# A two-deep ring of split weights, filled at the end of a unit's turn, in a diffusion backbone with experts

### What is the reference?

```python
def mixer(h_c, h_x, need_ctx, w_in, w_out, ...):
    u_x = h_x @ w_in                     # (256, 2048)
    u_c = h_c @ w_in if need_ctx else h_c @ w_in[:, :D_LRU]
    ...                                  # dwconv, gates, scans, GLU, 31-tap conv, layernorm
    return jnp.concatenate([lru, conf], axis=-1) @ w_out

def swiglu(h, w1, w3, w2):
    return (jax.nn.silu(h @ w1) * (h @ w3)) @ w2

for l in range(DEPTH):                   # DEPTH = 2
    m_x = jax.nn.silu(c) @ w_mod[l] + b_mod[l]
    m_c = jax.nn.silu(c_ctx) @ w_mod[l] + b_mod[l]
    ...
    o_c, o_x = mixer(modulate(rmsnorm(xc, ...)), modulate(rmsnorm(x, ...)), ...)
    ...
    y = swiglu(h, ffn_w1[j], ffn_w3[j], ffn_w2[j]) if l % 2 == 0 else moe_swiglu(...)
```

### What does the change do?

The hi/lo ring before the experts has two slots instead of three, so that `hi(u)` waits for TensorE to be through with the split unit two places earlier in the list of split units, no longer three. The calls `hi(u + 2)` and `lo(u + 2)` move from the start of turn u to its end, behind the work that follows the product of u. The raw ring stays at three. The eighth of the first modulation units no longer lies in a hi/lo slot. The expert stage keeps its five slots, and its buffers shift in memory.

```diff
-RING = 3
+RING, RING_W = 3, 2
...
-    wh = [sb(f"w_hi{s}", [P, UW], F32R)[0] for s in range(RING)]
-    wl = [sb(f"w_lo{s}", [P, UW], F32R)[0] for s in range(RING)]
+    wh = [sb(f"w_hi{s}", [P, UW], F32R)[0] for s in range(RING_W)]
+    wl = [sb(f"w_lo{s}", [P, UW], F32R)[0] for s in range(RING_W)]
...
-    first_at = [hH_at + i * UW * 4 for i in range(4)] + [e_ + i * UW * 4 for i in range(3)] + [wl2_at]
+    first_at = [hH_at + i * UW * 4 for i in range(4)] + [e_ + i * UW * 4 for i in range(4)]
...
     def split_slot(u):
 
-        return SPLIT.index(u) % RING
+        return SPLIT.index(u) % RING_W
...
                 act.wait_ge(*loaded(u))
-                before = SPLIT.index(u) - RING
-                if before >= -1:
-                    act.wait_ge(sem["mm_done"], USED[SPLIT[before]] if before >= 0 else MM[("ad", 0, KD - 1)])
+                before = SPLIT.index(u) - RING_W
+                if before >= 0:
+                    act.wait_ge(sem["mm_done"], USED[SPLIT[before]])
                 inc(copy(wh[s][:, 0:n], raw_of(u)[:, 0:n]), "hi_done")
...
             for u, (kind, a, i) in enumerate(UNITS):     # ScalarE
-                if u + 2 < NU:
-                    hi(u + 2)
...
+                if u + 2 < NU:
+                    hi(u + 2)
...
             for u, (kind, a, i) in enumerate(UNITS):     # VectorE
-                if u + 2 < NU:
-                    lo(u + 2)
...
+                if u + 2 < NU:
+                    lo(u + 2)
```

More of the change, by code:

```diff
@@ L153, in dit_kernel @@
     wh0_at = place["at"]
-    wh = [sb(f"w_hi{s}", [P, UW], F32R)[0] for s in range(RING)]
-    wl = [sb(f"w_lo{s}", [P, UW], F32R)[0] for s in range(RING)]
+    wh = [sb(f"w_hi{s}", [P, UW], F32R)[0] for s in range(RING_W)]
+    wl = [sb(f"w_lo{s}", [P, UW], F32R)[0] for s in range(RING_W)]
     scratch = place["at"]
-    wl2_at = scratch - UW * 4
     gate_r, nb_at, _ = sb("decay_a", [P, 2, T])
@@ L203, in dit_kernel @@
         raw.append(t)
-    for s in range(RING, NW):
+    for s in range(RING_W, NW):
         t, _, e_ = sb(f"w_hi{s}", [P, UW], F32R, at=e_)
```

### What did one profiled run look like?

One profiled execution on the slowest core, in us unless ns is written; L12 is line 12 of the kernel. 1 busy time (PEld: TensorE's weight loads), 2 busy tenths in 40 slices (PEclk: granted clock), 3 DMA queues, 4 the chain that ended last, 5 costly groups with the idle time before them and its releaser, 6 DMA issues.

```text
span 1840.0 us, 21606 instructions
## 1 busy us (share of the span) xinstructions
PE 1654.1 (90%) x7803; PEld 1327.2 (72%) x7803; DVE 1354.2 (74%) x1409; ACT 991.2 (54%) x875; POOL 251.8 (14%) x317
## 2 busy tenths in 40 slices
PE   3777978799999999787759999999999999999993
PEld 2455546588788886655758888888888888888882
DVE  1688964755546666678349888888888889898985
ACT  0413743222122123358237777878787878787873
POOL 1292231210010010565220000000000000000000
PEclk8889988899999999789869999999999999999997
DMA  9344452463445555120069999999999999999995
GB/s 317 118 138 137 137 160 69 130 213 126 149 138 177 189 172 161 57 73 20 0 263 371 375 386 365 396 370 400 362 398 360 406 355 402 357 408 349 406 364 192
DMA packets 194836, 458.47 MB, mean 249 GB/s; under 512 B 9184, under 2 KB 101344, under 8 KB 194784
## 3 DMA queue, kind: packets, MB, share of 16 engines
q1 hardware_dynamic: 191456, 449.37, 66.9%
q0 software_dynamic: 1664, 5.24, 0.8%
q10 hardware_dynamic: 1664, 3.16, 0.6%
HBM read 441.49 MB, written 16.25 MB: 249 GB/s over the span
## 4 chain that ended last, share of the span: by engine, by line
issue 49%; PE 33%; DVE 8%; POOL 4%; ACT 3%; DMA 2%; ACTq 0%; POOLq 0%; DVEq 0%
PE bank L1401 26%; PE bank L1427 2%; DVE conv_out L1038 2%; DMA pos_t<-in_pos_t 2%; PE bank L1391 2%; DVE h L1023 1%; POOL tap_diags L565 1%; POOL pool_product L554 1%; POOL conv_out L556 1%; PE bank L1414 1%; DVE w_lo L929 1%; DVE rstd L989 1%; PE bank L1494 1%; DVE rec_conv L1054 1%; PE bank L1503 1%
## 5 line engine op out<-in xcount | busy, mean ns | idle before, releaser
L607 ACT ACTIVATE w_hi<-raw 128x2048 fp32r<-128x2048 f32 (+1 forms) x375 | 680.7, 1829 | 290.3 <-PE bank L1636 92.5
L1267 DVE TENSOR_TENSOR w_lo<-raw,w_hi 128x2048 fp32r<-128x2048 f32 (+1 forms) x317 | 678.9, 2168 | 98.8 <-ACT w_hi L607 98.7
L1401 PE MATMUL bank<-h_hi,w_hi 128*128 128x512 f32 (+1 forms) x736 | 293.1, 398 | 79.0 <-POOL h_lo L533 42.5
L1401 PE MATMUL bank<-h_hi,w_lo 128*128 128x512 f32 (+1 forms) x736 | 280.4, 381 | 0.0
L1401 PE MATMUL bank<-h_lo,w_hi 128*128 128x512 f32 (+1 forms) x736 | 279.7, 380 | 0.0
L1636 PE MATMUL bank<-w_hi,xe_hi 128*128 128x512 f32 x864 | 255.1, 377 | 1.5 <-DVE xe_lo L1299 1.5
L1636 PE MATMUL bank<-w_hi,xe_lo 128*128 128x512 f32 x864 | 252.6, 374 | 0.0
L1636 PE MATMUL bank<-w_lo,xe_hi 128*128 128x512 f32 x864 | 251.9, 373 | 0.0
L1401 PEld LDWEIGHTS bank<-h_hi,w_hi 128*128 128x128 f32 x736 | 146.8, 199 | 116.1 <-issue 40.1
L929 DVE TENSOR_TENSOR w_lo<-raw,w_hi 128x2048 fp32r<-128x2048 f32 (+1 forms) x58 | 132.0, 2283 | 64.8 <-ACT w_hi L607 64.8
L1636 PEld LDWEIGHTS bank<-w_hi,xe_lo 128*128 128x128 f32 x864 | 152.5, 188 | 29.1
(11 more groups left out here) (205 smaller groups left out, 1813.9 us busy)
## 6 DMA issues: line engine op xcount, KB each, us to landing
raw<-in_moe_w SPq DMA_DIRECT2D x250, 1024.0 KB, 7.4
raw<-in_moe_w SPq DMA_DIRECT2D x72, 768.0 KB, 5.4
raw<-in_w_mod SPq DMA_DIRECT2D x40, 1024.0 KB, 6.0
raw<-in_ffn_w SPq DMA_DIRECT2D x30, 1024.0 KB, 5.4
raw<-in_w_in SPq DMA_DIRECT2D x16, 1024.0 KB, 5.6
first_mod<-in_w_mod SPq DMA_DIRECT2D x8, 1024.0 KB, 23.7
raw<-in_w_out SPq DMA_DIRECT2D x8, 1024.0 KB, 5.1
x_by_slot<-zeros SPq DMA_DIRECT2D x12, 512.0 KB, 7.2
```

The source lines that it names most:

```text
L607: return nc.scalar.activation(dst, src, ACT.Copy, scale=scale)
L1267: inc(V.tensor_tensor(wl[s][:, 0:n], raw[i % NR][:, 0:n], wh[s][:, 0:n].bitcast(F32), ALU.subtract), "e_lo")
L1401: last = mm(dst, l_[:, w_], r_[:, k, sel], start=(n == 0), stop=(n == 3 * k_n - 1))
```

### How fast was the old version?

| | |
|---|---|
| median of 3 runs | 1843.8 us (1841.29 to 1844.97) |
| the profiled execution's own time | 1841.91 us |
| its span | 1840.0 us |
| TensorE / VectorE / ScalarE / GpSimd busy | 1654.1 / 1354.2 / 991.2 / 251.8 us |
| L607 `w_hi`, x375, mean | 1829 ns |
| L929 `w_lo` before the experts, x58, mean | 2283 ns |
| L1401 TensorE products before the experts | 3 x 736, in 293.1, 280.4 and 279.7 us |

### What happened to the run time?

Change in run time: +5.9%.

The changed kernel takes 1952.39 us (1950.31 to 1954.12) against 1843.14 us before: a ratio of 1.0592, with an interval of 1.0574 to 1.0611, or 109 us more. The work is the same, 21606 instructions; what grew is the time in which TensorE stood, and the time at a lower clock.

The account below looks back on a forecast made before the run. TensorE, busy without a gap in the dense SwiGLU, was taken as the bound, so late splits lengthen the run. Terms of 20 + 22 + 15 + 7 = 64 us gave 1908 us, with a range of 1878 to 1936 us.

Parts of the forecast that it names:

- The mechanism in the dense SwiGLU: Dense SwiGLU: past a modulation unit, unit u + 2 is wanted next, but its split starts only once product u is evicted.
- consecutive f units: Dense SwiGLU: f units in succession hide the late split behind their 11 us product.
- 20 us behind f3 units: Dense SwiGLU: TensorE stands some 5 us three times, and about half that twice more ahead of an f2 unit.
- 22 us behind f2 units: Dense SwiGLU: two residuals and the remainder, less 0.6 us for the modulation's small products: 2.7 us, eight times.
- half of the gap hides behind a wait that is there anyway: Dense SwiGLU, twice behind f3: the next f2 unit waits for its operands anyway, so about half of 5 us counts.
- the right term: Layer 0's input projection: VectorE's total is unchanged, only waits sent back by later products count, 2 us for eight units, 15 us.
- Layer 1's short projections and the units behind a norm: Layer 1's short projections and units behind a norm: together they add an estimated 7 us.
- The experts: Expert stage: untouched by the change.
- The strongest way to a faster kernel: Before the SwiGLU: earlier taps and bank evictions outweigh its stalls, about 1836 us; chance of faster 0.03.

### Why was the prediction right in its direction and wrong in its size?

The main cause is the place of the calls. A unit of weights is split, by ScalarE's rounding (`w_hi`) and VectorE's remainder (`w_lo`), before TensorE can multiply it. f1 and f3 are units of the SwiGLU's two up projections, f2 of its down projection; modulation units, which aren't split, stand between some of them. Each engine works through the list of units, one turn for each.

With only the two calls moved to the end of the turn, and three slots kept, the kernel took 1946.63 us; with two slots, and the calls back at the start of the turn wherever two slots allow it, it took 1843.69 us, against 1843.8 us before. So with early calls the ring's depth costs nothing, and putting the split behind its turn's evictions, taps and scans costs 103 of the 109 us. The other 6 us come only where late calls and two slots are together; they were found in layer 1's and layer 0's projections and the SwiGLU's products, and not explained further. The forecast, slower, was right; its 1908 us, with a range to 1936, was too low by 44 us.

- The mechanism in the dense SwiGLU was right. Where a modulation unit stands behind an f3 or an f2 unit u, unit u + 2 is wanted next and its split now follows the product of u. All thirteen places showed it (the weakest by 0.8 us), and consecutive f units lost nothing. Behind an f1 unit a modulation unit did no harm, in eleven places, since an f1 turn has no eviction to wait for. The gaps were forecast at 20 us behind f3 units and 22 us behind f2 units, and measured 26.0 and 20.6 us. Too low was only the idea that ahead of an f2 unit half of the gap hides behind a wait that is there anyway: those two gaps grew by 5.4 and 4.4 us.
- The step that failed in this stage was a term left out. The sum priced a gap as TensorE's wait alone. In the thirteen places 3.2 to 6 us lie between the start of one unit's last large product and that of the next unit's first. Behind twelve of them, in which TensorE stood for 2.5 to 5.2 us, its granted clock fell to 1.2 GHz for a part of the products that followed, so that a unit of 10.8 us took 12.3 to 13.6 us (and one of 8.1 us up to 9.7): 24.3 us more in all. In the thirteenth it ran other products and stood for 0.7 us ahead of the next unit, and its clock stayed at 2.4 GHz. With products that nobody reads put into twelve of the gaps, the waits stayed as long, the products behind them took 10.8 us again, and the kernel took 1929.4 instead of 1952.4 us.
- In layer 0's projections the right term was named and mis-sized, and another left out. The prediction said that VectorE's total is unchanged, so that only waits sent back by a later product count, 2 us for each of eight units, 15 us (multiplied out, 16). The loss was 37.4 us. The input projection's products make 9 us of it, again at a lower clock: those of the second, third and fifth unit ran at a granted clock of 0.78 to 0.80, and at 1.00 before. Left out were the decay rates, 9 us of small operations that now stand ahead of the third unit's remainder together with its taps; that unit's gap grew by 13.1 us, the most of all.
- The rest of layer 0's loss came from a wait that the prediction took to be small. VectorE did work back to back before (10 us idle in 136) and the argument took that for a cushion. But it is a loop: the remainder stands behind taps and scan inputs, the product starts later, its eviction and gates come later, and VectorE stands in its own order at an instruction that waits for them, 10.16 us at a single scan input, with the next remainder behind it. Its idle time in this stage grew from 10 to 51 us with 126 us of work both times. With only the remainder late the kernel took 1943.5 us; with the remainder moved ahead of scan inputs and taps, but still behind the evictions and the decay rates, 1910.7 us, and the stage's input projection lost 9.5 instead of 39.3 us. The third unit was late in both, by 15.7 and 11.9 us; what followed it lost another 24 us in the one and nothing in the other.
- Layer 1's short projections and the units behind a norm were forecast at 7 us and measured 5 us. The experts didn't change, as forecast.
- The strongest way to a faster kernel, earlier taps and earlier evictions, didn't come: VectorE stood more, and layer 0's last tap ended at 285 us instead of 246 us.

In sum: 42 + 15 + 7 = 64 us forecast, against 46.6 + 24.3 + 37.4 + 5.1 = 113 us in the traces. The clock behind the SwiGLU's gaps makes half of the difference of 49 us, layer 0's projections most of the rest.

### What carries over to other kernels?

In a kernel whose engines walk one list in order, a preparation for unit u + 2 has the lead of the work that stands ahead of it in its engine's order, whatever the depth of its ring; look for the places where another unit without preparation stands between, since there "two units ahead" means "the next one", and ask whether the turn it is called in has anything to wait for. Where a smaller ring forbids an early call in a few turns, move it in those turns only. When pricing a gap on a full TensorE, add the products behind it at the lower clock, and don't count a full VectorE as a cushion when part of what it waits for is made from its own output.

### What did the runs show that was not expected?

- The clock's share was large: gaps that added 46.6 us cost another 24.3 us. It wasn't strictly tied to the gap: ahead of one f1 unit the same gap of 3.7 us cost 2.5 us more in the changed kernel and nothing with late calls and three slots.
- The wait that looked most like a cause was harmless. ScalarE's rounding waited 205.7 us for TensorE in the slow kernel, and 224.9 us in the kernel with two slots that is as fast as before.
- Useless products made the slow kernel faster, by 23 us.
